# Hybrid mixer and grouped MoE on one core: GpSimd's order of gathers, scatters and factor copies, fillers and routing steps moved

## The chip, the cores and the metric

One Trainium2 chip, of which the kernel uses one core. The metric is the device time of one launch in microseconds. The kernel before takes 959.35 us, the median of three runs (958.7 to 959.48). All is float32 (large products are made of two fp32r halves, see below).

## The reference, cut to what matters

One decoder layer over 1024 tokens of width 1024. The mixer (convolution, stick-breaking attention, gated linear attention) and the first layer norm come ahead of what changes here. Behind them:

```python
scores = sigmoid(t @ router_w)                    # (T, 16)
sel = scores + router_bias
# best group of 4 experts by the sum of its two best; in it the two best experts
top_w = top_w / sum(top_w)                        # gates of the two experts of a token
y = zeros_like(t)
for e in range(16):
    h = silu(t @ w1[e]) * (t @ w3[e])             # 1024 -> 512
    y = y + gate[:, e:e+1] * (h @ w2[e])          # 512 -> 1024
x = layer_norm(ALPHA * x + y, ln2_g, ln2_b)
```

Each token has two experts, so an expert has some 128 tokens. The kernel gives each 160 places and would take a second pass over all experts where one has more.

## The kernel before, in words

After the first layer norm every token row stands in two buffers in HBM: x1_scratch (in blocks for the gathers) and sum_scratch (to which the experts' outputs are added). The routing is computed on VectorE, with small matmuls on TensorE for prefix sums. It gives for every token two rows of a table slot_tokens in HBM, and the token's number and gate are scattered there by GpSimd: `scatter(c)`, 8 indirect DMAs for each of the two choices (L684 to L689). Each expert later reads its 160 entries back (`load_table`, two DMAs), makes quarter-row indexes of them (`quarters`), gathers its token rows with five indirect DMAs into xg (`gather`: one for the 32 spare rows, four for the 128 whole ones), copies the gates from the table into slotG (`gates`) and, when the expert's outputs yA and yB are there, adds them to sum_scratch with two indirect DMAs (`add_rows`).

The first three experts (numbers 0 to 2) don't go through the table: their slots are computed by small matmuls (`slot_tokens`, `spread_slots`, `slot_gates` on TensorE, `spare_rows`, `quarter_rows`, `slot_factors` on VectorE), their gathers are `first_gather(b)`, their adds `add_first(b)`, and their factors lie in slotF. Expert 0's whole rows are gathered from sum_scratch into xgA and transposed by TensorE (`first_transposes`). From expert 3 on the factor of each row comes from slotG, of which there is one buffer.

One expert is a block on each engine (`pe_block`, `act_block`, `dve_block`):
- SyncE loads its 12 weight pieces er, 128 x 1024 each, as soon as the piece of the expert before is used up.
- ScalarE makes the high half eh of each piece, VectorE the low half el = er - eh.
- TensorE starts with `spare_gu` (gate and up products of the 32 spare rows, straight from er), then `rows_gu` (three matmuls for each product: eh xh, el xh, eh xl; piece p waits for el_ok), a transpose of hB, the up product, `spare_y`, transposes of hA, and the down product.
- VectorE's order in a block: el of pieces 4 and 5, hB, el of pieces 6 to 11, hA, xT of expert b+1 (it waits for the gather), hTl, xB of expert b+1, xl of expert b+1, el of pieces 0 to 3 of expert b+1, yA's first half.
- ScalarE's order: eh of 4 and 5, silB, eh of 6 to 9, silA, eh of 10 and 11, hTB, hTh, xh of expert b+1, eh of piece 0 of expert b+1, yB, eh of pieces 1 to 3 of expert b+1, yA's second half.

The lines of ScalarE on which the order of slotG bears (`wait_gate` waits for slot_ok, which `gates` sends; y_out counts adds that have landed):

```python
1688                     if not buf:
1689                         act.wait_ge(S["y_out"], 32 * b)
1690                 wait_gate(act, b)
1691                 act.activation(yBs[buf][:, :], yB_bank, ACT.Copy, scale=gate_of(b, buf)[:, 1:2])\
1692                     .then_inc(S["yB_ev"], 1)
1693                 if nxt:
1694                     for p in range(1, 4):
1695                         piece_hi(b + 1, p)
```

GpSimd is written out by hand (`pool_pass` and `step`). For expert b it does, in this order: the factor copy of expert b-2, the indexes of expert b, the gather of expert b (which waits until VectorE has transposed xg of expert b-1, in the block of expert b-2), the table load of expert b+1 and the adds of expert b-2. All waits are counts on semaphores in the instruction order of each engine; nothing is planned by a scheduler. `spin(n)` puts n matmuls of 128 x 384 bf16 on zeros into TensorE's queue. `link` on VectorE makes each routing step wait for the one before it.

Of the kernel before, what the change touches and what calls it, by code (L numbers as in the profile page):

```python
# [138 lines left out]
def build(nc, I, out):  # L139
    ctx = ExitStack()  # L140
    with ctx:
# [468 lines left out]
        def _(pool):  # L610
# [85 lines left out]
            def first_gather(b):  # L696

                pool.wait_ge(S["first_ok"], 2 * b + 1)
                pool.indirect_dma_start(xg[b % 2][:, NB - 1, :], None, x1_quarters, bass.IndirectOffsetOnAxis(firstQ[:, b, NB - 1:NB], 0))\
                    .then_inc(S["xgB_in"], 16)  # L700
                pool.wait_ge(S["first_ok"], 2 * b + 2)
                if b == 0:
                    pool.indirect_dma_start(xgAs[0][:, :], None, sum_dram, bass.IndirectOffsetOnAxis(firstA[:, 0:1], 0)).then_inc(S["sg_in"], 16)
                for c in range(NB - 1) if b else ():
                    pool.indirect_dma_start(xg[b % 2][:, c, :], None, x1_quarters, bass.IndirectOffsetOnAxis(firstQ[:, b, c:c + 1], 0))\
                        .then_inc(S["xg_in"], 16)

            first_gather(0)
            pool.wait_ge(S["xgB_in"], 16)
            first_gather(1)  # L710
            scatter(0)
            scatter(1)
# [3 lines left out]
            pool.wait_ge(S["xg_in"], 16 * (NB - 1))  # L716
            first_gather(2)

# [12 lines left out]

            for c in range(2):
                pool.wait_ge(S[f"idl_st{c}"], 16 * (NT + 1 - c))
# [17 lines left out]
            def gather(r, b, buf=0, ready=None):  # L751
# [5 lines left out]
                pool.wait_ge(S["xg_in"], 16 * (NB - 1) * (b - 1))  # L757
# [27 lines left out]
            def step(r, b, ahead=True):  # L785
                gates((r + 2) % 4, b - 2)
                quarters(r, b)
                gather(r, b)
                if ahead:
                    load_table((r + 1) % 4, b + 1)  # L790
                add_rows((r + 2) % 4, b - 2)

            def pool_pass(j):
                b0 = NE * j
                if isinstance(j, int):
                    load_table(3, 3)
                    add_first(0)
# [4 lines left out]
                    for u in range(4):  # L802
                        if u:
                            gates((u + 2) % 4, 2 + u)
                        quarters(u, 4 + u)
                        gather(u, 4 + u)
                        load_table((u + 1) % 4, 5 + u)
                        if u:
                            add_rows((u + 2) % 4, 2 + u)
                        else:  # L810
                            add_first(2)
# [93 lines left out]
        def _(pe):  # L905
# [287 lines left out]
            def slot_tokens(b):  # L1193
# [8 lines left out]
                if b < 2:  # L1202
                    spin((12, 4)[b], (None, po[:, 0:GLA_W])[b])
# [25 lines left out]
            spin(7)  # L1229
# [4 lines left out]
            def first_transposes():  # L1234

                pe.wait_ge(S["sg_in"], 16)
# [75 lines left out]
            def pe_block(b, nxt, buf=0, nbuf=0):  # L1312
                if first_block(b):
                    pe.wait_ge(S["selm_ok"], 3 * NQ + 2)
                    spread_slots(1)
                    spare_gu(b, range(0, 2))
                    first_transposes()
                    spare_gu(b, range(2, NF))
                else:
                    spare_gu(b)  # L1320
# [492 lines left out]
        def _(dve):  # L1813
# [209 lines left out]
            def rows_turn(b, buf):  # L2023

                dve.wait_ge(S["xg_in"], 16 * (NB - 1) * b)
# [114 lines left out]
            quarter_rows(1)  # L2140
# [25 lines left out]
            link(dve.scalar_tensor_tensor(rrow[:, :, :], rtmp[:, :, :], float((NE - 1) * TW), rrow[:, :, :], ALU.mult, ALU.add))  # L2166
            link(dve.scalar_tensor_tensor(rtmp[:, :, :], rrow[:, :, :], -BIG, rmask[:, :, :], ALU.add, ALU.mult))
# [9 lines left out]
            row_gates(0)  # L2177

# [31 lines left out]
            def spare_sums(b):  # L2210

                dve.wait_ge(S["sg_in"], 48)
# [15 lines left out]
            def row_sums(b, h):  # L2228

                hsl = slice(h * 512, h * 512 + 512)  # L2230
                dve.wait_ge(S["sg_in"], 48)
# [108 lines left out]
            def dve_pass(j):  # L2340
# [7 lines left out]
                if isinstance(j, int):  # L2348
                    for p in range(2, AHEAD):
                        piece_lo(b0, p)  # L2350
# [48 lines left out]
```

## Time and profile before

| | before |
|---|---|
| median of the runs | 959.35 us |
| profiled execution, its own time | 959.35 us |
| its span (first to last instruction) | 957.7 us |
| mean granted clock of TensorE | 0.984 |
| PE busy | 907.1 us (95%) |
| PEld (weight load) busy | 704.8 us (74%) |
| DVE (VectorE) busy | 630.0 us (66%) |
| ACT (ScalarE) busy | 482.1 us (50%) |
| POOL (GpSimd) busy | 281.8 us (29%) |
| HBM traffic | 143.81 MB read, 24.54 MB written |

PE is TensorE's matmuls, PEld its weight loads, which overlap them. The routing lies between about 534 and 557 us, the experts between 551 and 930 us, the last layer norm behind them. In a timeline row the columns are: start in us from the span's start, busy us, engine, line, operation, out<-in, shape, count of instructions that were merged, and in brackets the idle time of that engine just before, with what ended it. A row of several merged instructions lasts from the first to the last. "<-issue" means that nothing in the profile was waited for.

### The profile page before, as it was taken

The page shows a single profiled execution, that of the slowest core. Times are in us where ns is not written, and L with a number is a line of the kernel's source. Part 1 is how long each engine was busy: PE and PEld are TensorE (multiplying, and loading weights), DVE is VectorE, ACT ScalarE, POOL GpSimd, SP SyncE. Part 2 cuts the span into 40 slices and gives each one's busy share as a digit, 9 for nine tenths or more (in the row PEclk, how much of TensorE's full clock was granted, in tenths as well). Part 3 has the DMA queues.
Part 4 walks back from the last instruction along what each step waited for, and adds up shares of the span by engine and source line. Part 5 has one row for each costly group of instructions (what it writes and reads, how often), then busy time and mean ns, then how long its engine had stood idle before and what let it go on. Part 6 is the DMA issues. An engine that isn't in the chain of part 4 may idle for free.

```text
span 957.7 us, 16841 instructions
## 1 busy us (share of the span) xinstructions
PE 907.1 (95%) x6272; PEld 704.8 (74%) x6272; DVE 630.0 (66%) x833; ACT 482.1 (50%) x756; POOL 281.8 (29%) x250
## 2 busy tenths in 40 slices
PE   9999999999999999979999989999999999999970
PEld 7788999897777777758888667677777777777750
DVE  4211732666564665686655898888888888888785
ACT  3221532225564464662222616666666666666683
POOL 3000000000000000022000078666666666666334
PEclk9999999999999999999999999999999999999995
DMA  9301111001010030028632279999999999999973
GB/s 263 72 23 44 45 45 44 1 1 45 23 44 23 23 78 28 17 92 322 255 132 110 89 213 267 331 352 352 328 334 328 334 335 326 323 321 330 341 268 149
DMA packets 102140, 168.90 MB, mean 176 GB/s; under 512 B 24949, under 2 KB 48685, under 8 KB 102080
## 3 DMA queue, kind: packets, MB, share of 16 engines
q1 hardware_dynamic: 88720, 143.74, 43.7%
q0 software_dynamic: 10320, 23.18, 10.1%
q10 hardware_dynamic: 3040, 1.19, 0.5%
q8 instruction: 37, 0.61, 0.3%
q14 instruction: 23, 0.19, 0.1%
HBM read 143.81 MB, written 24.54 MB: 176 GB/s over the span
## 4 chain that ended last, share of the span: by engine, by line
PE 85%; DVE 6%; ACT 3%; DMA 3%; issue 2%; POOL 1%; SPq 0%; POOLq 0%; DVEq 0%; ACTq 0%
PE bank L896 11%; PE bank L898 11%; PE bank L897 11%; PE pz L896 7%; PE pz L897 7%; PE pz L898 7%; PE pz L1252 5%; PE bank L1356 3%; PE pz L1012 3%; PE pz L1279 3%; PE bank L1350 3%; PE bank L1357 3%; PE bank L1090 3%; PE bank L1106 2%; POOL slot_tokens L688 1%
## 5 line engine op out<-in xcount | busy, mean ns | idle before, releaser
L2014 DVE TENSOR_TENSOR el<-er,eh 128x1024 fp32r<-128x1024 f32 x192 | 223.9, 1219 | 29.9 <-ACT eh L1603 29.8
L1603 ACT ACTIVATE eh<-er 128x1024 fp32r<-128x1024 f32 x192 | 189.8, 1050 | 7.7 <-PE pz L898 7.7
L635 POOL MEMSET rw<- 128x128 f32 x1 | 0.2, 207 | 415.1 <-DVE mix L1938 415.1
L1945 DVE TENSOR_TENSOR_SCAN Qs<-Qs,own 128x128 f32<-128x128 f32 (+7 forms) x48 | 65.0, 1354 | 69.7 <-ACT Qs L1490 69.7
L896 PE MATMUL bank<-xT_hi,w_hi 128*128 128x512 f32 (+1 forms) x264 | 106.1, 402 | 1.9 <-DVE xT_lo L1830 1.9
L896 PE MATMUL pz<-eh,xh 128*128 128x512 f32 x256 | 102.8, 402 | 1.1 <-DVE xl L2035 1.1
L898 PE MATMUL bank<-xT_hi,w_lo 128*128 128x512 f32 (+1 forms) x264 | 102.4, 388 | 0.0
L897 PE MATMUL bank<-xT_lo,w_hi 128*128 128x512 f32 (+1 forms) x264 | 101.9, 386 | 0.0
L897 PE MATMUL pz<-el,xh 128*128 128x512 f32 x256 | 99.9, 390 | 0.0
L898 PE MATMUL pz<-eh,xl 128*128 128x512 f32 x256 | 99.8, 390 | 0.0
L762 POOL DMA_INDIRECT xg<-x_scratch,tabQ x52 | 82.3, 1582 | 15.8 <-issue 15.8
L896 PE MATMUL bank<-w_hi,xT_hi 128*128 128x384 f32 x192 | 65.0, 338 | 1.3 <-ACT kteN L1505 1.3
L898 PE MATMUL bank<-w_hi,xT_lo 128*128 128x384 f32 x192 | 64.2, 335 | 0.0
L897 PE MATMUL bank<-w_lo,xT_hi 128*128 128x384 f32 x192 | 64.2, 334 | 0.0
L896 PEld LDWEIGHTS pz<-eh,xh 128*128 128x128 f32 x256 | 48.2, 188 | 18.1 <-issue 6.2
L896 PEld LDWEIGHTS bank<-xT_hi,w_hi 128*128 128x128 f32 x264 | 50.2, 190 | 12.0 <-DVE xT_lo L1830 2.1
L1252 PE MATMUL pz<-er,xB 128*32 128x256 f32 x1024 | 58.8, 381 | 0.0
L898 PEld LDWEIGHTS bank<-xT_hi,w_lo 128*128 128x128 f32 x264 | 50.0, 189 | 10.6
L897 PEld LDWEIGHTS bank<-xT_lo,w_hi 128*128 128x128 f32 x264 | 50.1, 190 | 8.8
L898 PEld LDWEIGHTS pz<-eh,xl 128*128 128x128 f32 x256 | 48.1, 188 | 10.3
L897 PEld LDWEIGHTS pz<-el,xh 128*128 128x128 f32 x256 | 48.1, 188 | 8.9
L1252 PEld LDWEIGHTS pz<-er,xB 128*32 128x32 f32 x1024 | 31.5, 110 | 24.5 <-issue 5.5
(358 smaller groups left out, 1830.1 us busy)
## 6 DMA issues: line engine op xcount, KB each, us to landing
er<-in_w_dram SPq DMA_DIRECT2D x192, 512.0 KB, 7.6
w_raw<-in_w_in_dram SPq DMA_DIRECT2D x21, 512.0 KB, 3.8
x_row<-in_x_dram SPq DMA_DIRECT2D x8, 512.0 KB, 8.9
xres<-in_x_dram SPq DMA_DIRECT2D x8, 512.0 KB, 5.7
sum_scratch<-x SPq DMA_DIRECT2D x8, 512.0 KB, 4.0
x_scratch<-x1p SPq DMA_DIRECT2D x8, 512.0 KB, 2.6
cx<-sum_scratch SPq DMA_DIRECT2D x8, 512.0 KB, 7.6
out_dram<-cx SPq DMA_DIRECT2D x5, 512.0 KB, 3.0
```

The source lines that it names most:

```text
L762: pool.indirect_dma_start(xg[buf][:, c, :], None, x1_quarters, bass.IndirectOffsetOnAxis(tabQ[r][:, c:c + 1], 0))\
L896: pe.matmul(dst, lh, rh, start=(k == k_first), stop=False)
L897: pe.matmul(dst, lh, rl, start=False, stop=False)
L898: last = pe.matmul(dst, ll, rh, start=False, stop=(k == k_last))
L1012: last = pe.matmul(pz[h][:, c:e], q[r, 0, own], q[r, 1, c:e], start=True, stop=True)
L1090: last = pe.matmul(po[64 * h:64 * h + 64, 0:P], sv[keys, j, (2 * p + h) * SB_D:(2 * p + h + 1) * SB_D], aT[keys, h, j, :], start=(j == 0), ...
L1252: last = pe.matmul(guB[g * TR:(g + 1) * TR, :].rearrange("p (m f) -> p m f", m=2), xB[:, k, :], both, start=(k == 0), stop=(k == NK - 1), ...
L1279: last = pe.matmul(yB_bank[g * TR:(g + 1) * TR, :], hTB[:, f, :], er[:, p, g * DQ:(g + 1) * DQ], start=(f == 0), stop=(f == NF - 1), skip_ ...
L1350: last = pe.matmul(pp[half][:, :], hTl[:, f, :], k_of(eh, p, half), start=False, stop=(f == NF - 1))
L1603: act.activation(eh[:, p, :], er[:, p, :], ACT.Copy).then_inc(S["eh_ok"], 1)
L1945: dve.tensor_tensor_scan(Qs[:, h, 0:W][:, ::-1], Qs[:, h, 0:W][:, ::-1], own1[:, T - W:][:, ::-1], 0.0, ALU.mult, ALU.max).then_inc(S["sca ...
L2014: dve.tensor_tensor(el[:, p, :], er[:, p, :], eh[:, p, :].bitcast(F32), ALU.subtract).then_inc(S["el_ok"], 1)
```

## The change

- GpSimd, start: xgA's gather counts on xg_in instead of sg_in; the gather for expert 1 also waits for it; `scatter(1)` moves behind `first_gather(2)`; `add_first(0)` moves from behind the first table load to ahead of the wait for the landed scatters.
- GpSimd, every expert from 3 on: `gates` moves from ahead of `quarters` and `gather` to behind the table load, right ahead of `add_rows`. In the last two calls of a pass (experts 14 and 15) it stays.
- TensorE: the fillers in `slot_tokens` go (12 and 4), `spin(7)` is `spin(6)`; in block 0 the first half of `spare_gu` comes ahead of `spread_slots(1)`.
- VectorE: `quarter_rows(1)` moves behind the first routing steps of the row numbers, and the split of piece 2 of expert 0 moves ahead of `x_lo(0)`.
- The counts in the waits on xg_in and sg_in follow.

```diff
--- before.py
+++ after.py
@@ -700,21 +700,22 @@
                     .then_inc(S["xgB_in"], 16)
                 pool.wait_ge(S["first_ok"], 2 * b + 2)
                 if b == 0:
-                    pool.indirect_dma_start(xgAs[0][:, :], None, sum_dram, bass.IndirectOffsetOnAxis(firstA[:, 0:1], 0)).then_inc(S["sg_in"], 16)
+                    pool.indirect_dma_start(xgAs[0][:, :], None, sum_dram, bass.IndirectOffsetOnAxis(firstA[:, 0:1], 0)).then_inc(S["xg_in"], 16)
                 for c in range(NB - 1) if b else ():
                     pool.indirect_dma_start(xg[b % 2][:, c, :], None, x1_quarters, bass.IndirectOffsetOnAxis(firstQ[:, b, c:c + 1], 0))\
                         .then_inc(S["xg_in"], 16)
 
             first_gather(0)
             pool.wait_ge(S["xgB_in"], 16)
+            pool.wait_ge(S["xg_in"], 16)
             first_gather(1)
             scatter(0)
-            scatter(1)
             pool.wait_ge(S["xBt_ok"], 1)
             pool.wait_ge(S["xTt_ok"], 1)
             pool.wait_ge(S["xgB_in"], 32)
-            pool.wait_ge(S["xg_in"], 16 * (NB - 1))
+            pool.wait_ge(S["xg_in"], 16 * NB)
             first_gather(2)
+            scatter(1)
 
             def add_first(b):
 
@@ -729,6 +730,7 @@
                 pool.indirect_dma_start(sum_dram, bass.IndirectOffsetOnAxis(addA[:, b:b + 1], 0), yAs[b % 2][:, :], None, compute_op=ALU.add)\
                     .then_inc(S["y_out"], 16)
 
+            add_first(0)
             for c in range(2):
                 pool.wait_ge(S[f"idl_st{c}"], 16 * (NT + 1 - c))
 
@@ -754,7 +756,7 @@
                 pool.wait_ge(S["xBt_ok"], b - buf)
                 pool.wait_ge(S["xTt_ok"], b - buf)
                 pool.wait_ge(S["xgB_in"], 16 * b)
-                pool.wait_ge(S["xg_in"], 16 * (NB - 1) * (b - 1))
+                pool.wait_ge(S["xg_in"], 16 * (NB - 1) * b - 16 * (NB - 2))
                 pool.sem_inc(S["pool_go"], 1)
                 pool.indirect_dma_start(xg[buf][:, NB - 1, :], None, x1_quarters, bass.IndirectOffsetOnAxis(tabQ[r][:, NB - 1:NB], 0))\
                     .then_inc(S["xgB_in"], 16)
@@ -783,29 +785,27 @@
                     .then_inc(S["y_out"], 16)
 
             def step(r, b, ahead=True):
-                gates((r + 2) % 4, b - 2)
                 quarters(r, b)
                 gather(r, b)
                 if ahead:
                     load_table((r + 1) % 4, b + 1)
+                gates((r + 2) % 4, b - 2)
                 add_rows((r + 2) % 4, b - 2)
 
             def pool_pass(j):
                 b0 = NE * j
                 if isinstance(j, int):
                     load_table(3, 3)
-                    add_first(0)
                     quarters(3, 3)
                     gather(3, 3)
                     load_table(0, 4)
                     add_first(1)
                     for u in range(4):
-                        if u:
-                            gates((u + 2) % 4, 2 + u)
                         quarters(u, 4 + u)
                         gather(u, 4 + u)
                         load_table((u + 1) % 4, 5 + u)
                         if u:
+                            gates((u + 2) % 4, 2 + u)
                             add_rows((u + 2) % 4, 2 + u)
                         else:
                             add_first(2)
@@ -1199,8 +1199,6 @@
                         last = pe.matmul(sids_bank[b % 2][1][g * TR:(g + 1) * TR, 0:2], oneh[:, b % 2, i, P:TW], idb[:, :, i],
                                          start=(i == 0), stop=(i == NT - 1), skip_group_check=True)
                 last.then_inc(S["sids_ps"], 1)
-                if b < 2:
-                    spin((12, 4)[b], (None, po[:, 0:GLA_W])[b])
                 pe.wait_ge(S["oneh_ok"], n + 2)
                 for i in range(NT):
                     last = pe.matmul(sids_bank[b % 2][0][:, 0:2], oneh[:, b % 2, i, 0:P], idb[:, :, i], start=(i == 0), stop=(i == NT - 1),
@@ -1226,14 +1224,14 @@
                 last.then_inc(S["sidg_ps"], 1)
 
             slot_tokens(0)
-            spin(7)
+            spin(6)
             slot_gates(0)
             slot_tokens(1)
             slot_gates(1)
 
             def first_transposes():
 
-                pe.wait_ge(S["sg_in"], 16)
+                pe.wait_ge(S["xg_in"], 16)
                 for k in range(NK):
                     last = pe.transpose(xb[k // 4][:, k % 4, :], xgAs[0][:, k * P:(k + 1) * P], ident[:, :])
                 last.then_inc(S["xTt_ok"], 1)
@@ -1311,9 +1309,9 @@
 
             def pe_block(b, nxt, buf=0, nbuf=0):
                 if first_block(b):
+                    spare_gu(b, range(0, 2))
                     pe.wait_ge(S["selm_ok"], 3 * NQ + 2)
                     spread_slots(1)
-                    spare_gu(b, range(0, 2))
                     first_transposes()
                     spare_gu(b, range(2, NF))
                 else:
@@ -2022,7 +2020,7 @@
 
             def rows_turn(b, buf):
 
-                dve.wait_ge(S["xg_in"], 16 * (NB - 1) * b)
+                dve.wait_ge(S["xg_in"], 16 * (NB - 1) * b + 16)
                 dve.wait_ge(S["piece_done"], (NPIECE - 1) * (b - 1) + 2 * NF)
                 dve.transpose(xT[:, :, :].rearrange("p k (c s) -> p c k s", c=NB - 1),
                               xg[buf][:, 0:NB - 1, :].rearrange("p c (k r) -> p c k r", k=NK)).then_inc(S["xTt_ok"], 1)
@@ -2137,7 +2135,6 @@
             dve.wait_ge(S["selm_ok"], 3 * NQ + 2)
             slot_masks(1)
             piece_lo(0, 1)
-            quarter_rows(1)
 
             def slot_factors(b):
 
@@ -2164,6 +2161,8 @@
             link(dve.tensor_scalar(rtmp[:, :, :], rtmp[:, :, :], -WHOLE, None, ALU.add))
             link(dve.tensor_tensor(rrow[:, :, :], rpos[:, 0:NT, :], bc(ecol[:, :], NT), ALU.add))
             link(dve.scalar_tensor_tensor(rrow[:, :, :], rtmp[:, :, :], float((NE - 1) * TW), rrow[:, :, :], ALU.mult, ALU.add))
+            quarter_rows(1)
+
             link(dve.scalar_tensor_tensor(rtmp[:, :, :], rrow[:, :, :], -BIG, rmask[:, :, :], ALU.add, ALU.mult))
             link(dve.tensor_reduce(rr12[:, 0, :], rtmp[:, :, :], AX.X, ALU.min))
             link(dve.tensor_scalar(rr12[:, 0, :], rr12[:, 0, :], BIG, None, ALU.add))
@@ -2175,6 +2174,7 @@
                 dve.tensor_copy(rows_u[:, c, :], rr12[:, c, :]).then_inc(S["route_ok"], 1)
 
             row_gates(0)
+            piece_lo(0, 2)
 
             def second_rows():
 
@@ -2209,7 +2209,7 @@
 
             def spare_sums(b):
 
-                dve.wait_ge(S["sg_in"], 48)
+                dve.wait_ge(S["sg_in"], 32)
                 dve.wait_ge(S["raw_done"], NPIECE * b + NPIECE)
                 dve.scalar_tensor_tensor(xgBs[0][:, :], yB_bank, gate_of(b, 0)[:, 1:2], xgBs[0][:, :], ALU.mult, ALU.add).then_inc(S["yB_ev"], 1)
                 dve.wait_ge(S["yB_ev"], b + 1)
@@ -2228,7 +2228,7 @@
             def row_sums(b, h):
 
                 hsl = slice(h * 512, h * 512 + 512)
-                dve.wait_ge(S["sg_in"], 48)
+                dve.wait_ge(S["sg_in"], 32)
                 dve.wait_ge(S["rowsA_ps"], 2 * b + h + 1)
                 dve.scalar_tensor_tensor(xgAs[0][:, hsl], pp[h][:, :], gate_of(b, 0)[:, 0:1], xgAs[0][:, hsl], ALU.mult, ALU.add)\
                     .then_inc(S[f"yA{h}_ev"], 1)
@@ -2346,7 +2346,7 @@
                     rows_turn(b0, 0)
                 x_lo(b0)
                 if isinstance(j, int):
-                    for p in range(2, AHEAD):
+                    for p in range(3, AHEAD):
                         piece_lo(b0, p)
                     slot_keys(2)
                     slot_hits(2, 0)
```

## Rows read from the trace of the kernel before

**Rows 1.** Window of experts: stretch, length, engines busy, PEclk, DMA share, GB/s.

```profile
700.00:750.00 50.00, 50.00 (x372) 36.18 (x365) 40.70 (x42) 33.13 (x43) 33.69 (x26) 1.00 1.00 329
```

**Rows 2.** Chain of waits: start, us, engine or DMA, tile, line, count.

```profile
604.70 3.59 PE pz L1252 x64
...
904.83 3.59 PE pz L1252 x64
```

**Rows 3.** Timeline of ScalarE, end of experts 2 and 3.

```profile
625.27 0.47 ACT L1691 ACTIVATE yB<-pz,slotF 128x256 f32<-128x256 f32 x1 [1.62 <-issue]
625.65 2.94 ACT L1603 ACTIVATE eh<-er 128x1024 fp32r<-128x1024 f32 x3
...
646.90 0.48 ACT L1691 ACTIVATE yB<-pz,slotG 128x256 f32<-128x256 f32 x1 [0.16 <-DMA sum_scratch<-yA,addA]
```

**Rows 4.** Timeline of VectorE, expert 2 into 3.

```profile
619.58 0.69 DVE L2319 TENSOR_TENSOR hA<-silA,pz 128x512 f32<-128x512 f32 x1 [1.63 <-PE pz L898]
...
622.40 0.43 DVE L2021 STREAM_TRANSPOSE xB<-xg 128x256 f32<-128x256 f32 x1
...
626.73 3.50 DVE L2014 TENSOR_TENSOR el<-er,eh 128x1024 fp32r<-128x1024 f32 x3 [1.63 <-ACT eh L1603]
630.14 0.74 DVE L2338 TENSOR_SCALAR yA<-bank,slotF 128x512 f32<-128x512 f32 x1
630.81 2.35 DVE L2014 TENSOR_TENSOR el<-er,eh 128x1024 fp32r<-128x1024 f32 x2
...
633.27 4.62 DVE L2014 TENSOR_TENSOR el<-er,eh 128x1024 fp32r<-128x1024 f32 x4
```

**Rows 5.** Timeline of GpSimd, gathers of experts 4 and 5.

```profile
623.67 1.24 POOL L759 DMA_INDIRECT xg<-x_scratch,tabQ  x1 [5.58 <-DVE xB L2021]
625.21 0.97 POOL L762 DMA_INDIRECT xg<-x_scratch,tabQ  x1 [0.30 <-issue]
...
629.08 1.96 POOL L762 DMA_INDIRECT xg<-x_scratch,tabQ  x1 [0.30 <-issue]
...
638.82 1.12 POOL L767 COPY slotG<-tab 128x2 f32<-128x2 f32 x1
...
654.64 0.77 POOL L742 DMA_DIRECT2D tab<-slot_tokens  x1
...
656.41 2.18 POOL L777 DMA_INDIRECT sum_scratch<-yB,tabQ  x1 [0.30 <-issue]
```

**Rows 6.** Factor copies by line: duration ns min/median/max, first and last start us.

```profile
L767 POOL COPY slotG<-tab x13: 722/1652/1676, 638.8 to 908.6; 128x2 f32<-128x2 f32 x13
```

**Rows 7.** Timelines of VectorE and TensorE, end of expert 1.

```profile
598.91 1.25 DVE L2027 STREAM_TRANSPOSE xT<-xg 128x1024 f32<-128x1024 f32 x1 [2.38 <-DMA xg<-x_scratch,firstQ]
...
600.78 1.19 PE L1350 MATMUL bank<-eh,hTl 128*128 128x512 f32 x4 [0.35 <-DVE hTl L2326]
```

**Rows 8.** Timeline of TensorE, routing and expert 0.

```profile
545.11 2.12 PE L910 MATMUL pz<-zb 128*128 128x384 bf16 x12
...
553.73 1.09 PE L1238 MATMUL bank<-ident,xgA 128*128 128x128 f32 x8 [0.76 <-DMA xgA<-sum_scratch,firstA]
...
566.28 0.33 PE L1327 MATMUL pz<-ident,hB 128*128 128x128 f32 x1 [1.67 <-DVE hB L2304]
```

**Rows 9.** The scatters by line: duration ns min/median/max, first and last start us.

```profile
L688 POOL DMA_INDIRECT slot_tokens<-tokg,rows_u x16: 968/1218/2019, 557.9 to 582.8; - x16
```

**Rows 10.** Chain of waits, start to landing of a scatter and a gather.

```profile
582.75 9.69 DMA slot_tokens<-tokg,rows_u
592.66 6.22 DMA xg<-x_scratch,firstQ
```

**Rows 11.** Timeline of GpSimd, experts 2 and 3.

```profile
593.89 0.79 POOL L742 DMA_DIRECT2D tab<-slot_tokens  x1
...
609.96 0.95 POOL L762 DMA_INDIRECT xg<-x_scratch,tabQ  x1 [0.30 <-issue]
...
615.47 1.58 POOL L729 DMA_INDIRECT sum_scratch<-yA,addA  x1 [0.30 <-issue]
```

## Prediction before the run

> **What bounds the kernel now.** I read the page first, then the windows, the chain of waits, and the timelines of the five engines between 540 and 700 us. From about 605 us on the kernel runs experts 2 to 15 one after another, and TensorE has no gap there: 50.00 us busy in a 50 us window at a granted clock of 1.00 [rows 1]. The chain of waits shows the same group, the 64 gate/up matmuls that open an expert, at 604.70 and 13 experts later at 904.83 [rows 2]: (904.83 - 604.70) / 13 = 23.09 us per expert. So in this stage TensorE sets the end, and an edit costs nothing until some other loop needs more than 23.09 us per expert.
>
> The reader should look at one loop in particular. At the end of expert b, ScalarE scales the spare rows into yB with the gate factors in slotG, and it waits for that factor in its own instruction order. Behind that wait stand the splits eh of pieces 1 to 3 of expert b+1. For expert 3 the factor copy on GpSimd starts at 638.82 [rows 5], and yB starts at 646.90 [rows 3]: the factor is there 7 us ahead of its use, so nobody waits for it.
>
> **The factor copy (gates).** From expert 3 on the change moves the copy from ahead of the gather of expert b+2 to behind that gather and the table load of b+3. The gather waits for VectorE's xB transpose of expert b+1, which comes shortly before yB of expert b in ScalarE's order. I write times relative to the start of that transpose, 622.40 [rows 4].
> - The gather's first indirect DMA starts 623.67 - 622.40 = 1.27 later and the second 1.54 behind it [rows 5]. With 0.97 and a 0.30 gap for each further one the group ends at 1.27 + 1.54 + 3 x 1.27 + 0.97 = 7.59.
> - The two table DMAs take 656.41 - 0.30 - 654.64 = 1.47 [rows 5], end 9.06.
> - The copy takes 0.72 to 1.68 [rows 6], and starts at the end of the work before it or overlaps it somewhat. I take it done at 9.5, and yB at 9.6.
>
> In the kernel before, yB of expert 3 ran about 1.4 after its transpose (646.90 against 622.40 + 23.09 = 645.49). So ScalarE now stands about 8 us, and everything behind it too: eh 1 to 3, yA, the next eh, silB. VectorE's splits el wait for eh, and TensorE needs both.
> - From yB to the first el behind it: 626.73 - 625.27 = 1.46 [rows 3, 4].
> - Then VectorE's own serial work, from the first of three el to the next xB: 630.14 - 626.73 = 3.41; yA 0.67; two el and hB, 633.27 - 630.81 = 2.46; six el at 4.62 / 4 = 1.155, 6.93 (less the overlap of neighbours, about 0.15); from hA to xB 622.40 - 619.58 = 2.82 [rows 4]. Together 16.1. ScalarE runs ahead of it (eh at 2.94 / 3 = 0.98 [rows 3]), and TensorE's work fits beneath it with about 4 us of gaps.
>
> The loop is closed: xB, gather, table, copy, yB, eh, el, hA, xB. It takes 9.6 + 1.46 + 16.1 = 27.2 us against 23.09, so 4.1 us more per expert. The loss recurs, since the next gather starts from the late xB. It is free only if yB starts within 23.09 - 17.6 = 5.5 us of the transpose, and the gather alone ends at 7.6. The loop is run for the factors of experts 3 to 13: the transposes of experts 4 to 15 have 11 intervals. The last has no table load in it, 2.6 instead of 4.1. Sum: 10 x 4.1 + 2.6 = 43.6 us.
>
> Bounds of this term come from GpSimd's speed. An indirect DMA takes 0.97 when VectorE has no split running, and 1.96 at 629.08, inside the three splits from 626.73 [rows 4, 5]. After the change VectorE has one xl and one el after the transpose, and then stands until yB, so I take 0.97. Lower end: the copy done right at 9.1, loop 26.8, 3.7 per expert, 39 us in all. Upper end: every indirect DMA at 1.96 and the copy at 1.68, which puts yB at 1.27 + 1.54 + 3 x 2.26 + 1.96 + 1.47 + 1.68 + 0.1 = 14.8, a loop of 32.4 and about 9.3 x 11 - 1.5 = 101 us.
> The Trainium skill bears on this: "GPSIMD Engine Reference", section 1, says that GpSimd's SBUF interfaces are shared with VectorE, with contention from VectorE instructions in a two-port mode or with two SBUF inputs. The split el has two SBUF inputs, and the 0.97 against 1.96 agrees with it. By this rule the loop slows GpSimd less than the slow rows say, since the wait itself empties VectorE, and the sum is the 43.6; without it the slow rows would give the 101.
>
> **The start of the experts.** The gather for expert 1 now waits until xgA has landed, which TensorE's wait shows to be just before 553.73 [rows 8]. Its five DMAs at about 1.27 each end at 560.1, and the first scatter starts at about 560.4 and not at 557.9 [rows 9]: GpSimd is 2.5 us late. Then the gather for expert 2 comes ahead of the second eight scatters. Gain: in the kernel before, VectorE waited 2.38 for that gather at 598.91, and TensorE 0.35 at 600.78 [rows 7]; that stall goes, since the gather is issued 11 us earlier. Next late is the other half: 16 scatters start from 557.9 to 582.8, one each 1.66 [rows 9], and the last eight move behind the gather group for expert 2 (five DMAs between 1.27 and 2.26 each; I take 9.2, as VectorE is busy there), so the last starts at about 582.8 + 2.5 + 9.2 = 594.5. It landed 9.69 after its start [rows 10], so about 604.2. The table load of expert 3, behind that landing, went at 593.89 [rows 11] and now at about 604.4: 10.5 later. The last indirect DMA of expert 3's gather moves from 609.96 to 620.5 and lands 6.22 after its start, as one did in [rows 10], at 626.7 [rows 10, 11]. VectorE wants it at 598.91 - 2.38 + 23.09 = 619.6, so it is 7 late. From block 1, 2.38 late cost 0.35, so about 2.0 is hidden, and TensorE loses 5. The sum-add of expert 1 (615.47 [rows 11]) moves by 10 too; yB of expert 2, which waits for its landing, started 625.27 - 615.47 = 9.8 behind it [rows 3, 11], so now at 635; and by the same 1.46 + 16.1 us the next transpose starts at 652.8, not 645.5. This path and the 5 us run side by side, so the larger counts: 7.3 us. Bounds: if the scatter lands in the 6.2 of the gather rather than 9.7 and GpSimd works at its quick pace, 3; if each of its some 15 DMAs on this stretch is 0.2 slower than I took, 10.
>
> **The routing stage.** 17 filler matmuls go, 12 of them in one run of 2.12 at 545.11 [rows 8]. They stand where TensorE waits for VectorE's masks anyway. I take 0; the most that could come back, were VectorE always ahead, is the 2.12. The split of piece 2 moves ahead of xl and delays TensorE's first expert matmul by 1.14. TensorE later waits 1.67 for hB at 566.28 [rows 8], and VectorE's total work ahead of hB is the same, so this is covered; uncovered, it costs 1.14. TensorE then has no work for some 1.8 us; a lower clock after it could cost up to about 2, but VectorE is the later one here. I take 0 for the stage. quarter_rows(1) and its matmul move to a place that is still ahead of GpSimd's wait for them, which now lies behind the landing of xgA: 0; late, it would cost GpSimd alone, under 1.
>
> **Sum.** 43.6 + 7.3 = 50.9; the stall of 0.35 that goes lies within the 7.3. The profiled execution took 959.35 us (span 957.7 and 1.65 around it), which is also the median of the runs shown. 959.35 + 50.9 = 1010.3.
>
> **Rivals.**
> - GpSimd stays slow, the upper bound: 959.4 + 101 + 7 = 1067; a half of it 1035. For it: the slow row at 629.08. Against it: the quick one beside an idle VectorE. Chance 0.09.
> - The factor wait is mostly absorbed: ScalarE's splits are so far ahead that TensorE finds its pieces in time, and only the start's 3 to 10 us and up to half of the loop's 43.6 are paid: 962 to 990. Against it: three queues in fixed order pass the wait on, and el of pieces 1 to 3 runs right behind its eh in [rows 3, 4]. Chance 0.08.
> - TensorE's gaps, three in each expert of 1 to 2 us, lower the granted clock from 2.4 to 1.2 GHz for parts of each expert. Against it: it stayed at 1.00 in [rows 1], but that had no gaps. Even 2 us more per expert gives 1032. Chance 0.06.
> - Not slower: the mechanism is the early gather for expert 2, which removes the 0.35 at 600.78, with nothing behind it. It decides only if the factor copy ends within 5.5 us of the transpose and the table of expert 3 is in time. Then 959.0. Against it: the 7.59 above. Chance 0.04.
>
> The forecast, 998 to 1024, has 0.73. **Range:** 992 to 1040, which takes in the half-slow GpSimd and the clock case, and leaves out the other rivals and the extreme. A measurement tells 0.2% (1.9 us) from no change: slower 0.95, same 0.03, faster 0.02.
>
> **What would show it.** In the profile after: ScalarE's yB of experts 3 to 13 waits about 8 us for slotG from GpSimd's copy; the opening matmuls of experts lie about 27.2 apart; GpSimd's indirect DMAs behind the transpose take 0.95, not 1.9; VectorE waits for xg about 7 us at 620; no wait at 600.8; hB near 566 as before. Wrong it would be if the spacing stays at 23.1, or if ScalarE's wait names something else.

## The result and the profile after

| | before | after |
|---|---|---|
| median | 959.41 us | 1003.5 us |
| lowest to highest | 958.7 to 960.83 (4 runs) | 1002.54 to 1004.42 (4 runs) |
| ratio, 95% interval | 1 | 1.0457 [1.044, 1.0476] |
| span of the profiled execution | 957.7 us | 1002.0 us |
| mean granted clock of TensorE | 0.984 | 0.979 |

The change costs 44.1 us. The forecast was 1010.3 with a range of 992 to 1040.

The page of the kernel after, first line of busy times and the row of TensorE in the 40 slices; the last line is that row in the kernel before:

```profile
PE 914.1 (91%) x6255; PEld 702.4 (70%) x6255; DVE 627.2 (63%) x833; ACT 479.2 (48%) x756; POOL 254.5 (25%) x250
...
PE   8999999999999999899998899989888988998980
...
PE   9999999999999999979999989999999999999970
```

TensorE does the same work (17 matmuls less), and between the 27th and the 39th slice it has eight 8s, where the kernel before has nothing but 9s from the 25th to the 38th. GpSimd is busy for less time than before, 254.5 against 281.8 us, with the same 250 instructions.

The waits of the kernel after, from 540 us on (engine, tile and line of the waiting instruction, what it waited for, us in total, times, longest):

```profile
DVE el L2012 <- ACT eh L1601: 94.4, 18, 8.0
ACT yB L1689 <- POOL slotG L769: 86.5, 11, 8.0
POOL xg L761 <- DVE xB L2019: 80.6, 11, 8.3
...
PE pz L896 <- DVE el L2012: 14.0, 10, 1.4
PE pz L1325 <- DVE hB L2304: 11.8, 12, 1.0
PE pz L1333 <- DVE hA L2319: 6.9, 12, 0.6
PE bank L1348 <- DVE hTl L2326: 4.0, 1, 4.0
```

Read the first three rows as one ring. VectorE waits for ScalarE's eh, ScalarE's yB waits 11 times for GpSimd's factor copy, and GpSimd's gather waits 11 times for VectorE's transpose. The wait for slotG did not exist before. The last four rows, of TensorE, are what comes out: short waits in every expert, and one long one. One turn of the ring on GpSimd (timeline; start, us, engine, line, operation, idle time before and what ended it), answering to [rows 5]:

```profile
679.42 1.24 POOL L761 DMA_INDIRECT xg<-x_scratch,tabQ  x1 [8.32 <-DVE xB L2019]
680.96 0.97 POOL L764 DMA_INDIRECT xg<-x_scratch,tabQ  x1 [0.30 <-issue]
...
684.73 0.95 POOL L764 DMA_INDIRECT xg<-x_scratch,tabQ  x1 [0.31 <-issue]
685.68 0.79 POOL L744 DMA_DIRECT2D tab<-slot_tokens  x1
686.45 0.74 POOL L745 DMA_DIRECT2D tab<-slot_tokens  x1
687.13 0.26 POOL L769 COPY slotG<-tab 128x2 f32<-128x2 f32 x1
...
706.15 1.23 POOL L761 DMA_INDIRECT xg<-x_scratch,tabQ  x1 [8.33 <-DVE xB L2019]
```

and on ScalarE, answering to [rows 3]:

```profile
678.36 1.05 ACT L1601 ACTIVATE eh<-er 128x1024 fp32r<-128x1024 f32 x1
687.42 0.47 ACT L1689 ACTIVATE yB<-pz,slotG 128x256 f32<-128x256 f32 x1 [8.01 <-POOL slotG L769]
687.79 2.94 ACT L1601 ACTIVATE eh<-er 128x1024 fp32r<-128x1024 f32 x3
```

The transpose that releases this gather started at 678.15. So the group ends 7.53 behind it, the copy ends 9.24 and yB starts 9.27 behind it, and the next turn begins 706.15 - 679.42 = 26.73 later, where experts were 23.09 apart [rows 2]. The transpose for expert 4 starts at 651.45 where it started at 645.49, and that for expert 15 at 943.91 where it started at 899.44 (the first expert's starts at 549.90 and started at 549.78). So the difference grows from 6.0 to 44.5 us. That is the whole result: 6 us up to expert 4, 38.5 in the ring.

### The profile page after: what moved, and what is told of

It is laid out like the page before. It is cut to its first block, busy times and chain, and to the rows that moved or that the text cites. A ratio compares the mean times of both kernels' runs of the same rounds, so it can differ in the third digit from the quotient of the medians.

```text
span 1002.0 us, 16808 instructions
## 1 busy us (share of the span) xinstructions
PE 914.1 (91%) x6255; PEld 702.4 (70%) x6255; DVE 627.2 (63%) x833; ACT 479.2 (48%) x756; POOL 254.5 (25%) x250
## 4 chain that ended last, share of the span: by engine, by line
PE 55%; DVE 15%; issue 13%; POOL 8%; ACT 5%; DMA 3%; DVEq 0%; SPq 0%; POOLq 0%; ACTq 0%
PE bank L896 11%; PE bank L898 11%; PE bank L897 11%; DVE el L2012 8%; POOL xg L764 4%; PE pz L1012 3%; PE bank L1090 2%; PE pz L896 2%; PE pz L897 2%; PE pz L898 2%; PE bank L1106 2%; POOL xg L761 1%; ACT eh L1601 1%; POOL slot_tokens L688 1%; PE pz L1250 1%
## 5 line engine op out<-in xcount | busy, mean ns | idle before, releaser
L764 POOL DMA_INDIRECT xg<-x_scratch,tabQ x52 | 52.2, 1004 | 15.8 <-issue 15.8
```

Of the source, the lines that this page charges most:

```text
L764: pool.indirect_dma_start(xg[buf][:, c, :], None, x1_quarters, bass.IndirectOffsetOnAxis(tabQ[r][:, c:c + 1], 0))\
```

## Experiments

Each was run beside the kernel before on the same chip. The transposes xB (VectorE) serve as marks: one starts in each expert, and the step between neighbours is the time that an expert takes.

### Only the factor copy moved

```diff
-                gates((r + 2) % 4, b - 2)
                 quarters(r, b)
                 gather(r, b)
                 if ahead:
                     load_table((r + 1) % 4, b + 1)
+                gates((r + 2) % 4, b - 2)
                 add_rows((r + 2) % 4, b - 2)
```

(and the same in the steps written out for experts 5 to 7; everything else as before)

> The kernel before with one edit: the factor copy moved behind the gather and the table load, nothing else. Theory (the closed loop transpose, gather, table load, copy, yB, el): the changed kernel shows 26.72 us between the gathers of neighbouring experts against 23.09, so 3.64 more for ten intervals and about 2.1 for the last, 38.5 us in all: 998 us. Rival (most of the 44 us comes from the new order at the start and from the lower clock in the routing, which the experts carry on): at most 975 us.

Measured: 998.55 us against 959.43, ratio 1.0416 [1.0399, 1.0434], so 39.1 us. yB starts 9.26 behind the transpose (671.46 to 680.72) and the steps are 26.74, one of them 27.87 and the last, with no table load, 25.24. This one edit carries most of the 44 us, and the rival of at most 975 falls.

### The changed kernel with the copy back

```diff
+                gates((r + 2) % 4, b - 2)
                 quarters(r, b)
                 gather(r, b)
                 if ahead:
                     load_table((r + 1) % 4, b + 1)
-                gates((r + 2) % 4, b - 2)
```

(and the same in the steps written out for experts 5 to 7)

> The changed kernel with the factor copy back in its old place; all else as changed. Theory: the loop is gone and only the start stays, where the transpose for expert 4 was 651.45 against 645.49, so 6 us: 965 us, with one stall of TensorE of about 4 us near 625. Rival (the loop explains all, the start's delay is taken up by slack once the copy is early): 959 to 960 us.

Measured: 965.23 us, 1.0057 [1.004, 1.0073], so 5.8 us slower than the kernel before. The waits of TensorE from 540 us on:

```profile
PE bank L1349 <- DVE hTl L2327: 4.0, 1, 4.0
PE pz L897 <- DVE xl L2034: 2.0, 1, 2.0
PE bank L1205 <- DVE oneh L2088: 1.8, 1, 1.8
```

All waits that came 10 to 12 times are gone and the single one of 4.0 at the end of expert 2 is still there. From expert 4 on the steps are 23.09 again (651.47, 674.56, 697.64). The two parts add up: 5.8 + 39.1 = 44.9 against 44.1.

### The copy at four other places

The copy was put at four more places of GpSimd's order, in the kernel before. Between the gather and the table load:

```diff
                 gather(r, b)
+                gates((r + 2) % 4, b - 2)
                 if ahead:
                     load_table((r + 1) % 4, b + 1)
```

> The kernel before, with the copy behind the gather but ahead of the table load. Theory: the loop is shorter by the two table DMAs, 1.5 us, so about 25.2 us for each expert, 2.1 more than 23.09, times 11: 982 to 983 us. Rival (the adds to sum_scratch and their landing, which also come late, close the loop and not the copy): as with the copy behind the table load, about 998 us.

Between the indexes and the gather:

```diff
-                gates((r + 2) % 4, b - 2)
                 quarters(r, b)
+                gates((r + 2) % 4, b - 2)
                 gather(r, b)
```

> The kernel before, with the copy moved past the index computation alone, so that it stands between it and the gather. Theory: only work behind the gather's wait for the transpose counts, and the copy is still done ahead of it: 959.4 us, within 0.2%. Rival (any place later in GpSimd's order costs, for instance through the adds or the indexes that slide): 961 us or more.

Inside the gather, behind its third indirect DMA, and then behind its fourth:

```diff
                 for c in range(NB - 1):
+                    if factor and c == 2:          # 3 for the fourth
+                        gates(*factor)
                     pool.indirect_dma_start(xg[buf][:, c, :], None, x1_quarters, ...
```

(in all four kernels the steps written out for experts 5 to 7 are changed alike)

> The kernel before with the factor copy behind the third of the five indirect DMAs of the gather. Theory (the loop is free while yB starts within 5.6 us of the transpose; 23.09 less the 17.49 of the rest of the loop, as measured in the changed kernel): the third DMA ends 1.27 + 1.54 + 1.27 + 0.97 = 5.05 behind the transpose, yB at 5.3 to 5.4, within the bound: 959 to 960.5 us. Rival (each us of lateness costs TensorE a us, with no free part, since all pieces are just in time): yB is 3.9 us later than before, about 40 us more, 1000 us.

> The same with the copy behind the fourth of the five indirect DMAs. Theory: yB at 5.05 + 0.30 + 0.95 + 0.3 = 6.6 behind the transpose, 1.0 over the bound, so 1.0 us for each of 11 experts: 970 us. Rival (no free part): 1013 us or the like; rival (the bound lies beyond the gather's end and only the table load counts): 959 to 961 us.

| place of the copy | yB behind the transpose | step of an expert | step - 23.09 | median | ratio, interval |
|---|---|---|---|---|---|
| before the gather | as before | 23.09 | 0.00 | 958.56 | 0.9992 [0.9982, 1.0003] |
| after the 3rd DMA | 5.27 | 23.09 | 0.00 | 960.15 | 1.0008 [0.9996, 1.002] |
| after the 4th DMA | 6.52 | 23.99 | 0.90 | 970.81 | 1.0125 [1.0105, 1.0145] |
| after the 5th DMA | 7.76 | 25.24 | 2.15 | 985.24 | 1.0266 [1.0248, 1.0283] |
| after the table load | 9.26 | 26.74 | 3.65 | 998.55 | 1.0416 [1.0399, 1.0434] |

This is the clearest finding. Subtract the fourth column from the second in the three slow rows: 5.62, 5.61, 5.61. So lateness is free up to 5.6 us, and beyond it each us costs one us per expert. At 5.27 it is still free (4 us later than before and no loss), at 6.52 it costs. The rivals that each us costs from the start, that the bound is the gather's end, or that the adds close the ring fall with this table. The one long step of each of the last four kernels of the table (see below) gives four more points: yB is 6.38, 7.64, 8.89 and 10.40 behind the transpose there, and the step is 0.77, 2.02, 3.27 and 4.78 over 23.09, so the difference is 5.61, 5.62, 5.62 and 5.62. The first of them, in the kernel with the copy after the 3rd DMA:

```profile
737.22 0.43 DVE L2020 STREAM_TRANSPOSE xB<-xg 128x256 f32<-128x256 f32 x1
...
743.60 0.47 ACT L1690 ACTIVATE yB<-pz,slotG 128x256 f32<-128x256 f32 x1 [5.13 <-POOL slotG L769]
...
761.08 0.44 DVE L2020 STREAM_TRANSPOSE xB<-xg 128x256 f32<-128x256 f32 x1
```

The copy before the gather costs nothing: passing the index computation is free, passing the gather is what costs, as it waits for the transpose.

In the kernel with the copy between gather and table load, the copy and yB follow each other so (GpSimd, then ScalarE):

```profile
723.91 1.24 POOL L759 DMA_INDIRECT xg<-x_scratch,tabQ  x1 [8.32 <-DVE xB L2021]
...
730.18 0.20 POOL L767 COPY slotG<-tab 128x2 f32<-128x2 f32 x1
730.31 0.79 POOL L742 DMA_DIRECT2D tab<-slot_tokens  x1
...
730.42 0.47 ACT L1691 ACTIVATE yB<-pz,slotG 128x256 f32<-128x256 f32 x1 [6.51 <-POOL slotG L767]
```

The time of this kernel was forecast at 982 to 983; it is 25.8 us over the kernel before, and 11 x 2.15 = 23.7. Of the missing 2.1, 1.1 is one step of 26.36 instead of 25.24: the gather for expert 9, the second one inside GpSimd's loop over experts 8 to 11, starts 1.95 behind its transpose and not 1.26, and takes 1.67 and not 1.24. The rest lies ahead of the ring: the first transpose of this execution starts 1.0 later than in the kernel before (550.78 against 549.78). The slow gather (GpSimd):

```profile
749.84 1.67 POOL L759 DMA_INDIRECT xg<-x_scratch,tabQ  x1 [9.02 <-issue]
```

The same row, hidden behind TensorE, stands in the kernel before (739.79, 1.67 long), and it cost 0.8 to 1.1 in the kernels with a copy moved behind the transpose, but not in the changed kernel, where this step is 26.71. The row stands in the ten kernels that keep GpSimd's old order at the start, and is missing in the three with the new order (the changed kernel, the one with the copy back, and the one of the next section). The profile doesn't show what GpSimd waits for there, and the cause stays open.

### The start alone

```diff
             scatter(0)
-            scatter(1)
             pool.wait_ge(S["xBt_ok"], 1)
 ...
             first_gather(2)
+            scatter(1)
 ...
+            add_first(0)
             for c in range(2):
                 pool.wait_ge(S[f"idl_st{c}"], 16 * (NT + 1 - c))
 ...
                     load_table(3, 3)
-                    add_first(0)
```

> The kernel before with only the order of GpSimd's start changed: the second eight scatters behind the gather for expert 2, and the first add ahead of the wait for the landed scatters; no wait on xgA's landing. Theory: the table read of expert 3 starts only when the last scatter has landed, which starts about 9 us later, so the gather for expert 3 is 4 to 5 us late at VectorE (in the changed kernel 6.04, of which 2.8 by the wait for xgA at the start, partly taken up), TensorE stalls 2 to 3 us at hTl, and the late add of expert 1 delays yB of expert 2: 962 to 965 us. Rival (the delay comes from the wait for xgA's landing ahead of the gather for expert 1): 959 to 960 us.

Measured: 967.07 us against 958.96, 1.0083 [1.0064, 1.0102], 8.1 us; in the trace the transpose for expert 4 is 6.6 later than before, counted from the first one. GpSimd, then VectorE:

```profile
573.24 1.70 POOL L705 DMA_INDIRECT xg<-x_scratch,firstQ  x1 [1.47 <-DVE firstQ L2117]
...
593.31 0.97 POOL L688 DMA_INDIRECT slot_tokens<-tokg,rows_u  x1 [0.30 <-issue]
...
601.59 0.79 POOL L743 DMA_DIRECT2D tab<-slot_tokens  x1 [3.54 <-DMA slot_tokens<-tokg,rows_u]
...
610.52 2.23 POOL L750 TENSOR_SCALAR tabQ<-tab,quad 128x5 uint32<-128x5 uint32 x1 [7.41 <-DMA tab<-slot_tokens]
...
625.65 1.25 DVE L2027 STREAM_TRANSPOSE xT<-xg 128x1024 f32<-128x1024 f32 x1 [6.95 <-DMA xg<-x_scratch,tabQ]
```

GpSimd's new order at the start is the cause of its loss, and the wait for xgA is not: without it the loss is as large. That the scatters do it, and not the first add, which moved too, is read from the rows: GpSimd still stands 3.54 behind the add until the last scatter has landed. The forecast of 962 to 965 was too low, since I had put 4 to 5 us of lateness where 6.95 came, and TensorE's wait for hTl was 4.9 and not 2 to 3. The trace is from the fastest of the four executions (964.83) and shows 6.6 of the 8.1.

I had thought that the wait for xgA was 2.8 of the 6.04. Counted from the first transpose, GpSimd starts its scatters 2.7 earlier without it (8.1 against 10.8), but the last one only 0.5 earlier (44.5 against 45.0): the gather for expert 2 now waits 1.47 for its indexes (the first row), and its first indirect DMA takes 1.76 and not 0.99. The table read then starts at 52.7 in both kernels. From the last scatter's start to the computation of the indexes for expert 3 it takes 610.52 - 593.31 = 17.2.

### The late gather and VectorE's order

```diff
-                if nxt:
+                late = isinstance(b, int) and b == 1
+                if nxt and not late:
                     rows_turn(b + 1, nbuf)
                 dve.wait_ge(S["hTh_ok"], b + 1)
                 dve.tensor_tensor(hTl[:, :, :], hTA_bank, ...
+                if nxt and late:
+                    rows_turn(b + 1, nbuf)
```

> The kernel before, with VectorE's order in expert 1 changed: hTl ahead of the transpose xT for expert 2, which waits for the late gather. Theory (the late gather for expert 2 hurts TensorE only through hTl, which stands behind it in VectorE's order): TensorE's wait for hTl at the end of expert 1 is gone, the step from the xB transpose of expert 3 to that of expert 1 shrinks by about 0.6 us, and the whole kernel by 0.6 us, 958.3 to 958.8, which is at the edge of what can be measured. Rival (the late gather then hurts through xl or xB, next in the queue): no gain, 959 us.

Measured: 958.68 us against 959.02, 0.9994 [0.9982, 1.0006]: not to be told from no change by the times. The trace shows the mechanism (VectorE):

```profile
595.94 0.69 DVE L2327 TENSOR_TENSOR hTl<-pz,hTh 128x512 fp32r<-128x512 f32 x1 [1.53 <-ACT hTh L1682]
597.24 1.25 DVE L2027 STREAM_TRANSPOSE xT<-xg 128x1024 f32<-128x1024 f32 x1 [0.61 <-DMA xg<-x_scratch,firstQ]
```

hTl goes ahead of the late gather, TensorE's wait for it [rows 7] is gone, and from the transpose for expert 1 to that for expert 3 it takes 619.63 - 575.69 = 43.94 instead of 44.60. TensorE's opening matmuls of experts 1 and 2 say the same: they are 601.87 - 578.76 = 23.11 apart, and were 604.63 - 580.90 = 23.73. So in the traces the late gather cost 0.6 to 0.7, and reordering VectorE gives it back without touching GpSimd. A gain is not shown by the times.

### The routing stage: fillers and moved steps

The fillers alone:

```diff
-                if b < 2:
-                    spin((12, 4)[b], (None, po[:, 0:GLA_W])[b])
 ...
-            spin(7)
+            spin(6)
```

> The kernel before without the 17 filler matmuls of the routing (12, 4 and one of the 7), nothing else. Theory (the loss of about 0.6 us at the opening of expert 1 in the changed kernel is TensorE's lower clock after the fillers are gone): the granted clock falls below 1.00 between 545 and 555 as it did there (0.75 and 0.57), hB comes near 566.5 instead of 565.95, and the kernel takes 0.3 to 1 us more, 959.7 to 960.4. Rival (the loss comes from the reordered steps, spread_slots behind spare_gu and the late quarter_rows, and fillers are worthless): hB at 565.8 to 566.0 and 959.3 us.

The moved steps alone (spare_gu ahead of spread_slots(1), late quarter_rows(1), early split of piece 2):

```diff
                 if first_block(b):
+                    spare_gu(b, range(0, 2))
                     pe.wait_ge(S["selm_ok"], 3 * NQ + 2)
                     spread_slots(1)
-                    spare_gu(b, range(0, 2))
 ...
             piece_lo(0, 1)
-            quarter_rows(1)
 ...
             link(dve.scalar_tensor_tensor(rrow[:, :, :], rtmp[:, :, :], float((NE - 1) * TW), ...
+            quarter_rows(1)
 ...
             row_gates(0)
+            piece_lo(0, 2)
```

> The kernel before with only the moved steps of the routing: spare_gu ahead of spread_slots(1), the late quarter_rows(1), the early split of piece 2; the fillers stay. Theory (the 0.6 us that the changed kernel loses at hB needs both: the lower clock after the fillers are gone, and spread_slots behind a spare_gu that it makes slow): granted clock 1.00 between 545 and 555, VectorE does not wait for spread_slots, TensorE's hB transpose 16.5 us behind VectorE's first xB transpose as before, 959 us. Rival (the reorder alone costs it): 17.0 to 17.1 us behind, and 959.7 us.

Both together:

> The same moved steps and no fillers: the whole routing stage of the changed kernel, with GpSimd as before. Theory: the clock falls to about 0.6, VectorE waits 0.9 for spread_slots, the hB transpose comes 17.0 to 17.1 us behind the first xB transpose, the kernel takes 0.6 us more, 959.7 us. Rival (what made the loss there was GpSimd's wait for xgA): 16.5 us behind, 959 us.

| | clock at 545 to 550, 550 to 555 | hB's transpose behind the first xB | median | ratio, interval |
|---|---|---|---|---|
| before | 1.00, 1.00 | 16.50 | | |
| after | 0.75, 0.57 | 17.06 | | |
| no fillers | 0.57, 0.74 | 16.57 | 959.49 | 1.0003 [0.9992, 1.0014] |
| moved steps | 1.00, 1.00 | 16.17 | 960.60 | 1.0015 [1.0001, 1.003] |
| both | 1.00, 0.55 | 17.25 | 961.64 | 1.0025 [1.0013, 1.0038] |

The changed kernel, windows (length, busy us of PE, PEld, DVE, ACT, POOL, PEclk, DMA share, GB/s) and VectorE:

```profile
545.00:550.00 5.00, 3.23 (x120) 2.19 (x119) 4.15 (x13) 2.31 (x3) 2.09 (x2) 0.75 0.12 34
550.00:555.00 5.00, 5.00 (x93) 2.96 (x87) 3.80 (x15) 0.00 (x0) 0.95 (x1) 0.57 0.41 131
...
554.82 0.22 DVE L2114 TENSOR_SCALAR sids<-pz,quad 128x4 f32<-128x4 f32 x1 [0.93 <-PE pz L1211]
```

Without the fillers TensorE stands 1.8 us, and the granted clock of the windows behind it reads 0.55 to 0.75, a mean between its two levels of 2.4 and 1.2 GHz. (The kernel with both changes runs its routing 1.4 later in its trace; its window from 555 to 560 reads 0.77.) The first half of spare_gu takes 3.65 instead of 1.93. My first reading, that this alone loses the 0.6 us, was wrong: with the steps in their old order spread_slots is done before the slow matmuls, and the fillers' going costs nothing (16.57). The moved steps alone even bring hB 0.3 earlier, where I had forecast no change. Only together is VectorE made to wait, 0.93 in the changed kernel, 1.10 in the last experiment.

The moved steps have a second effect that I had taken at nothing. With GpSimd as before, the gather for expert 1 needs quarter_rows(1) before xgA's landing plays a part (GpSimd, moved steps alone):

```profile
550.05 1.30 POOL L699 DMA_INDIRECT xg<-x_scratch,firstQ  x1 [2.15 <-DVE firstQ L2097]
553.30 0.95 POOL L705 DMA_INDIRECT xg<-x_scratch,firstQ  x1 [1.95 <-DVE firstQ L2117]
```

GpSimd runs later through its scatters, the gather for expert 2 lands later, and TensorE's wait for hTl at the end of expert 1 is 2.1 instead of 0.4 us. Counted from the first transpose, the one for expert 3 comes 1.4 later (74.02 against 72.62), which is nearly the 1.6 us of the median. In the changed kernel the late gather for expert 2 can't follow from it, because that gather goes ahead of the second scatters.

The kernel with both changes was forecast at 959.7 and took 961.64, so this second effect is missing in that forecast too. Its trace, from the slowest of its ten executions (964.92), shows one thing more. TensorE waits for hTl as long as with the moved steps alone, but here its clock falls behind the wait (TensorE, then the window behind it, in the kernel with both changes; then the same two with the moved steps alone):

```profile
604.66 1.70 PE L1348 MATMUL bank<-eh,hTl 128*128 128x512 f32 x4 [1.99 <-DVE hTl L2326]
605.00:610.00 5.00, 5.00 (x16) 3.75 (x14) 4.85 (x5) 4.27 (x6) 3.58 (x3) 0.66 1.08 288
...
600.93 1.21 PE L1350 MATMUL bank<-eh,hTl 128*128 128x512 f32 x4 [2.08 <-DVE hTl L2328]
605.00:610.00 5.00, 5.00 (x71) 3.15 (x64) 5.00 (x5) 4.46 (x7) 4.19 (x3) 1.00 1.02 365
```

The step to the transpose for expert 3 is then 23.36 where it is 21.79 with the moved steps alone. So two nearly equal waits, 1.99 and 2.08, left the clock at 0.66 and at 1.00, and the length of the wait alone does not decide.

## Why the forecast was right, and where it was off

- **TensorE bounds the experts and the change opens a ring that needs more.** Right, shown by the two kernels that move the copy alone and move it back, and by the table of five places.
- **The ring's length, 27.2.** It is 26.73. Transpose to yB was put at 9.6 and is 9.27: the table DMAs end at 9.04 as forecast (9.06), but the copy, taken as done at 9.5 from the 0.72 to 1.68 of [rows 6], takes 0.26 and overlaps them. The rest, put at 17.6, is 704.89 - 687.42 = 17.47, and the free part, put at 5.5, is 5.6. The last turn was put at 2.6 and is 943.91 - 918.69 - 23.09 = 2.1. Ring: 38.5 instead of 43.6, which is the lower end that was named, 39. This term is 5.1 of the 6.8 that the forecast was too high by, and the start is 1.3.
- **GpSimd's speed.** Of the two bounds, 0.97 and 1.96 for an indirect DMA, the first came, 0.94 to 0.98 in each turn behind the first, 1.23 to 1.25. The 52 of L764 are 52.2 us busy where they were 82.3. The rule of the Trainium skill ("GPSIMD Engine Reference", section 1) that a VectorE instruction with two SBUF inputs contends with GpSimd gives this side, and the trace agrees: VectorE stands for 8 us in each turn, and GpSimd is fast just then. That two inputs are needed for it, and not just any work of VectorE, no run here tells apart. The rival of a slow GpSimd (1067; a half of it was put at 1035, and the sum of its terms is 1039) is out.
- **The start.** The chain of lateness was right in its order and close in most links, 6.0 instead of 7.3. In the kernel after (GpSimd, VectorE, TensorE):

```profile
594.86 0.97 POOL L688 DMA_INDIRECT slot_tokens<-tokg,rows_u  x1 [0.30 <-issue]
...
602.65 0.78 POOL L744 DMA_DIRECT2D tab<-slot_tokens  x1 [3.04 <-DMA slot_tokens<-tokg,rows_u]
...
620.32 0.95 POOL L764 DMA_INDIRECT xg<-x_scratch,tabQ  x1 [0.30 <-issue]
...
626.29 1.25 DVE L2025 STREAM_TRANSPOSE xT<-xg 128x1024 f32<-128x1024 f32 x1 [6.04 <-DMA xg<-x_scratch,tabQ]
...
628.17 1.19 PE L1348 MATMUL bank<-eh,hTl 128*128 128x512 f32 x4 [4.01 <-DVE hTl L2326]
```

  Forecast: last scatter 594.5, table 604.4, last gather 620.5, landed 626.7, TensorE 5. The scatter landed after 7.8 and not 9.69 [rows 10], but the table read then took longer, so the gather was on time; yB of expert 2 came at 633.98 and not 635, as the add of expert 1 started at 625.06 and yB 8.9 behind it instead of 9.8. The late gather makes 628.04 - 622.40 = 5.6 of the loss; the late yB, 5.94 behind that transpose and so 0.33 over the free part, makes the step to expert 4 23.41 instead of 23.09. One link was wrong: quarter_rows(1) was put as ready in time, and GpSimd waited 1.39 for it inside the gather for expert 1, behind 3.97 for xgA. It doesn't show in the sum, as the first scatter still started at 560.65 against a forecast of 560.4.
- **The stall that goes.** Put at 0.35 by TensorE's row alone [rows 7]; between the marks it is 0.66, and 0.62 between TensorE's opening matmuls. So here the idle time in front of one matmul was less than what the late input cost. The profile's matmul ends are modelled, which may be the reason; no run tests it.
- **The routing stage, put at 0.** This step failed, by little: "VectorE is the later one here" held for the old order of the steps and not for the new one beside a lower clock. It cost 0.6 us at the opening of expert 1 (581.54 against 580.90). The stall that went gave the same back, so expert 2 opened at 604.62 against 604.63.
- **TensorE's gaps and the clock.** Three waits of up to 1.4, 1.0 and 0.6 in each expert, where I had 1 to 2 each. The granted clock is 1.00 in all windows from 650 to 950, so that rival is out. After the one wait of 4.0 near 625 it fell, to 0.72 in the window from 630 to 635.

## What to carry to other kernels

In a stage that one engine bounds, look for rings through the other engines: from an instruction back to itself through queues in fixed order. Here a small copy moved behind a wait cost nothing until the ring was as long as the stage's period, and beyond that its full lateness in every turn; the trace of the kernel before gave the free part, as the period less the rest of the ring, to 0.1 us (5.5 against 5.6). When a step is moved past others on a queue, read what those wait for, not how long they run.

## What the runs showed of the hardware

- A copy of 128 x 2 on GpSimd took 0.19 to 0.26 beside an idle VectorE, against 0.72 to 1.68 in the kernel before.
- TensorE's granted clock fell after a wait of 1.8 us (545 to 547 in the changed kernel, with little work on either side), of 2.0 us (near 604, both routing changes) and of 4.0 us (near 625, changed kernel). It stayed at 1.00 after one of 2.0 us (557.5 to 559.5, changed kernel), after one of 2.1 us (near 600, moved steps alone), and with the three waits of at most 1.4, 1.0 and 0.6 us in each expert of the changed kernel.
- The gather for expert 9, the second inside GpSimd's loop, ended about 1.1 us later behind its transpose than the others in the ten kernels with GpSimd's old order at the start, and not in the three with the new order. The cause stays open.
